# Spreading the gate-projection matmuls over the output stage of a hybrid decoder layer

### What is the reference?

```python
mod = c @ w_ada + b_ada                      # 9 rows x 4096 -> 12288
shift, scale, gate = jnp.split(mod, 3, axis=-1)
h = _rmsnorm(x, g_norm) * (1.0 + scale[:, None]) + shift[:, None]
proj = h @ w_in                              # then conv, RG-LRU and S5 branches
...
mixed = jnp.concatenate([out_a, out_b, out_c], axis=-1) @ w_out
x = x + gate[:, None] * mixed
y = _rmsnorm(x, g_final)
```

### What does the change do?

The gate slabs are no longer multiplied in four blocks of four. Behind slab c of a group come `per[c]` gate slabs: none behind 0, one behind 1, then two and one by turns behind 2 to 11, none behind 12 to 15. Each gate slab waits for its own landing. SyncE issues weight loads and gate loads by turns, one of each. The copy of the sum, the fold and the addition of the bias move one slab ahead.

```diff
@@ sync engine @@
                 for n in range(RING):
                     sp.wait_ge(w_lo_done, SLAB_O + r * RING + n + 1)
                     sp.dma_start(RAW[:, n], a["w"][SLAB_O + (r + 1) * RING + n]).then_inc(w_landed[n], 16)
-                for n in range(RING):
                     sp.wait_ge(gate_used, r * RING + n + 1)
                     sp.dma_start(ADA2[:, n], a["ada"][2 * ADA_J * SPG + (r + 1) * RING + n]).then_inc(
                         gate_landed[n], 16)
@@ tensor engine @@
             pe.wait_ge(c_back, 16)
+            per = [0, 1] + [2, 1] * 5 + [0] * 4
             with pe.Fori(0, N_O) as j:
+                n = 0
                 for c in range(SPG):
                     if c % 2 == 0:
                         pe.wait_ge(mix_lo_done, c // 2 + 1)
                     slab(SLAB_O + j * SPG, c, KT, Q_O + j, H_HI, H_LO, T)
-                    if c in GATE_AT:
-                        turn = GATE_AT.index(c)
-                        for n in range(RING):
-                            pe.wait_ge(gate_landed[n], 64 * j + 16 * (turn + 1))
-                        for n in range(RING):
-                            for kk in range(2):
-                                k = 2 * (RING * turn + n) + kk
-                                r = 32 * (k % 4)
-                                last = mm(A0[0][r:r + 32, :], CT[:, k, :], ADA2[:, n, kk, :], start=k < 4,
-                                          stop=k >= KT - 4)
-                            last.then_inc(gate_used, 1)
-                    if c == 14:
+                    for _ in range(per[c]):
+                        pe.wait_ge(gate_landed[n % RING], 64 * j + 16 * (n // RING + 1))
+                        for kk in range(2):
+                            k = 2 * n + kk
+                            r = 32 * (k % 4)
+                            last = mm(A0[0][r:r + 32, :], CT[:, k, :], ADA2[:, n % RING, kk, :], start=k < 4,
+                                      stop=k >= KT - 4)
+                        last.then_inc(gate_used, 1)
+                        n += 1
+                    if c == 13:
                         pe.wait_ge(gacc_out, j + 1)
                         pe.wait_ge(gmod_done, j + 1)
@@ scalar engine, group_o @@
-                for c in range(AHEAD, SPG + (1 if last_group else AHEAD)):
-                    if c < SPG or not last_group:
-                        hi(nb, c)
-                    if c == 16:
+                for c in range(AHEAD, SPG if last_group else AHEAD + SPG):
+                    hi(nb, c)
+                    if c == 15:
                         act.wait_ge(gate_used, 16 * (j + 1))
                         fn(ACC2[:], A0[0][:], ACT.Copy).then_inc(gacc_out, 1)
@@ vector engine, group_o @@
-                    if c == 17:
+                    if c == 16:
                         dve.wait_ge(gsel_done, j + 1)
```

More of the change, by code:

```diff
@@ L289, in build @@
         MIX_AT = (6, 8, 11, 13)
-        GATE_AT = (2, 6, 10, 13)
         FIN_DVE = 6
```

### What does the profiler show before the change?

How to read it: one execution, slowest core, us unless ns; L and a number is a source line. 1 busy time by engine, 2 the same in 40 slices (tenths; PEclk the granted TensorE clock), 3 DMA queues, 4 the chain that set the end, 5 groups by cost and what they waited for, 6 DMA issues and landing times.

```text
span 2129.1 us, 36851 instructions
## 1 busy us (share of the span) xinstructions
PE 1998.4 (94%) x13066; PEld 1728.7 (81%) x13066; DVE 1050.7 (49%) x1324; ACT 799.5 (38%) x1075; POOL 433.9 (20%) x501
## 2 busy tenths in 40 slices
PE   2887999999999998999989999999999999999994
PEld 0111777778999997989989899999988899899893
DVE  3812233333447677666677555555653333333334
ACT  3001223233234444444435545547563223332232
POOL 0000000000107765867667100000000000000001
PEclk9999999999999999999999999999999999999997
DMA  7999999998544434334433444354557867777663
GB/s 310 410 410 379 339 335 350 348 328 293 183 138 129 136 117 132 129 112 132 140 112 125 171 147 165 129 182 131 171 196 262 294 249 282 261 267 287 246 237 138
DMA packets 129150, 473.89 MB, mean 223 GB/s; under 512 B 14640, under 2 KB 15472, under 8 KB 128960
## 3 DMA queue, kind: packets, MB, share of 16 engines
q1 hardware_dynamic: 122256, 445.70, 58.2%
q0 software_dynamic: 4816, 18.10, 2.5%
q10 hardware_dynamic: 2016, 9.42, 1.1%
HBM read 463.09 MB, written 10.07 MB: 222 GB/s over the span
## 4 chain that ended last, share of the span: by engine, by line
PE 74%; POOL 7%; DMA 7%; issue 5%; DVE 4%; ACTq 1%; ACT 1%; SPq 0%; POOLq 0%; DVEq 0%
PE m L377 22%; PE m L379 21%; PE m L378 21%; DMA ada_ring<-in_ada 6%; PE aux L395 4%; PE aux L502 3%; POOL s_tmpp L1263 1%; POOL s_tmpp L1260 1%; PE aux L483 1%; DVE x L1187 1%; POOL cos L1221 1%; POOL s_h__105 L1259 1%; POOL sin L1219 1%; DMA ada_ring_x<-in_ada 1%; DVE w_lo L836 1%
## 5 line engine op out<-in xcount | busy, mean ns | idle before, releaser
L377 PE MATMUL m<-h_hi,w_hi 128*128 128x320 f32 x3584 | 1129.0, 315 | 4.4 <-DVE w_lo L836 4.3
L379 PE MATMUL m<-h_hi,w_lo 128*128 128x320 f32 x3584 | 1109.9, 310 | 0.0
L378 PE MATMUL m<-h_lo,w_hi 128*128 128x320 f32 x3584 | 1109.6, 310 | 0.0
L836 DVE TENSOR_TENSOR w_lo<-w_raw,w_hi 128x1024 fp32r<-128x1024 f32 x456 | 576.7, 1278 | 825.6 <-ACT w_hi L531 824.2
L531 ACT ACTIVATE w_hi<-w_raw 128x1024 fp32r<-128x1024 f32 x456 | 478.1, 1056 | 875.7 <-PE m L379 575.7
L377 PEld LDWEIGHTS m<-h_hi,w_hi 128*128 128x128 f32 x3584 | 675.3, 188 | 104.0 <-issue 91.8
L378 PEld LDWEIGHTS m<-h_lo,w_hi 128*128 128x128 f32 x3584 | 675.9, 189 | 0.8
L379 PEld LDWEIGHTS m<-h_hi,w_lo 128*128 128x128 f32 x3584 | 675.2, 188 | 0.0
L395 PE MATMUL aux<-ada_ring,c_T 128*32 128x512 f32 x512 | 124.6, 633 | 25.0 <-DMA ada_ring<-in_ada 25.0
L395 PEld LDWEIGHTS aux<-ada_ring,c_T 128*32 128x32 f32 x512 | 17.7, 111 | 125.7 <-DMA ada_ring<-in_ada 122.3
L395 PE MATMUL aux<-ada_ring_x,c_T 128*32 128x512 f32 x512 | 70.3, 612 | 3.6 <-DMA ada_ring_x<-in_ada 3.6
(11 more groups left out here) (237 smaller groups left out, 1534.5 us busy)
## 6 DMA issues: line engine op xcount, KB each, us to landing
w_raw<-in_w SPq DMA_DIRECT2D x456, 512.0 KB, 4.4
ada_ring<-in_ada SPq DMA_DIRECT2D x128, 512.0 KB, 9.0
ada_ring_x<-in_ada SPq DMA_DIRECT2D x128, 512.0 KB, 6.0
gate_ring<-in_ada SPq DMA_DIRECT2D x128, 512.0 KB, 5.8
x<-in_x ACTq DMA_DIRECT2D x1, 5120.0 KB, 16.7
x<-in_x POOLq DMA_DIRECT2D x8, 640.0 KB, 5.0
out_y<-x SPq DMA_DIRECT2D x7, 640.0 KB, 3.0
part_b<-part_b POOLq DMA_DIRECT2D x4, 688.0 KB, 6.2
```

The source lines that it names most:

```text
L377: mm(out, w_hi, hi[:, k, :], start=k == k0, stop=False)
L378: mm(out, w_hi, lo[:, k, :], start=False, stop=False)
L379: last = mm(out, w_lo, hi[:, k, :], start=False, stop=k == k0 + nk - 1)
L836: tt(W_LO[:, c % RING], RAW[:, c % RING].rearrange("p (k n) -> p k n", k=2), W_HI[:, c % RING].bitcast(F32), SUB).then_inc(w_lo_done, 1)
```

### What were the times without the change?

| | before |
|---|---|
| median of 3 runs | 2130.53 us (2130.06 to 2130.66) |
| the profiled execution: its time, its span | 2130.66 us, 2129.1 us |
| granted TensorE clock, mean over the span | 0.982 |
| busy share of the span: PE, DVE, ACT, POOL | 94%, 49%, 38%, 20% |
| chain that ended last: TensorE, of it the gate products (L502) | 74%, 3% |
| gate products: matmuls, mean of one, TensorE's idle time before them on DMA | 512, 613 ns, 4.0 us |
| gate loads: count, KB each, median from issue to landing | 128, 512.0, 5.8 us |

### What was expected?

TensorE was taken to bound the output stage; a group's gate products rise from 8.2 to 10.6 us, 2.35 us more, 18.8 us over eight groups, with no net first-group change, giving 2149.3 us, range 2143 to 2156 us.

### Did it help?

New time over old: 1.0154, so slower.

The changed kernel takes 2162.7 us (median of 4 runs, 2161.74 to 2164.5) against 2130.3 us for the kernel before beside it (2128.73 to 2130.66, 4 runs): ratio 1.0154, 95% interval 1.014 to 1.0169. It is 32.4 us slower where 18.8 us had been forecast, and lies above the forecast range.

A forecast was written before the change was run, and what follows sets the result against it.

The forecast's parts named there:

- the price of a visit with one slab: Gate products on TensorE: 0.43 us per slab plus 0.34 us fixed, so one slab alone would take 0.77 us.
- a visit has a fixed price: Gate products on TensorE: each visit costs a fixed 0.34 us for going into the narrow matmuls and back.
- no net change in the first group: First group on TensorE: the 4.0 us wait moves one slab earlier, keeps about its length; no net change counted.
- the new order of loads: Gate loads: at least two slabs, about 8 us, from free buffer to use against 5.8 us landing; few new waits.
- the earlier fold: Fold and copy of the gate sum, moved earlier: claimed to be off the path; no separate size given.
- strongest way to a faster kernel: Small visits' fixed part hides behind neighbouring matmuls; losing first wait's 4.0 us and 1.8 us gives 2124.7 us; faster 0.02.

### Why was the forecast right in direction and too small?

**The main cause.** A visit is one run of gate products between ordinary matmuls, and it holds one, two or four slabs. The products of the gate slabs use weights of 128x32 and write 32 rows each, so one k-tile occupies one of four 32-wide column groups of TensorE (the product goes to rows 32 x (k mod 4)). A slab has two k-tiles and fills two groups; its neighbour fills the other two, and both run at the same time. In the changed kernel six of eleven visits in a group carry a single slab. The trace shows that such a visit lasts 1.18 us and one with two slabs 1.19 us, so the single ones leave half the groups idle and pay the full time. A group pays 13.0 us for its gate products instead of 8.2 us. Its measured length went from 65.4 to 70.2 us, and the whole kernel from 2130.3 to 2162.7 us. With each product of a slab cut into two of 256 columns, so that a single slab fills all four groups, a visit with one slab fell from 1.18 to 0.77 us and the group from 70.2 to 67.7 us, though there were twice as many matmuls.

The trace shows the groups at work. These are stretches of 0.4 us at the start of a visit in the changed kernel, with one slab and with two (us, then busy time and number of the gate products' matmuls and weight loads, granted clock, DMA share, GB/s):

```profile
1647.80:1648.20 0.40, 0.39 (x2) 0.14 (x4) 1.00 0.00 0
1652.50:1652.90 0.40, 0.40 (x4) 0.16 (x8) 1.00 0.91 369
```

Of the four matmuls of one slab two run at first, side by side, and the other two start at 1648.26 us. Of the eight matmuls of two slabs four run at first and the other four start at 1652.96 us. Both visits are two rounds, 0.45 us apart; the one with a single slab fills each round by half.

The weight loads show the same. These are the loads (PEld) of a four-slab block in the kernel before, start us, length us, and the idle time in front in brackets:

```profile
1648.98 0.16 PEld L502 LDWEIGHTS aux<-gate_ring,c_T 128*32 128x32 f32 x8 [0.19 <-issue]
1649.44 0.13 PEld L502 LDWEIGHTS aux<-gate_ring,c_T 128*32 128x32 f32 x4 [0.30 <-issue]
1649.87 0.13 PEld L502 LDWEIGHTS aux<-gate_ring,c_T 128*32 128x32 f32 x4 [0.30 <-issue]
1650.83 0.19 PEld L377 LDWEIGHTS m<-h_hi,w_hi 128*128 128x128 f32 x1 [0.84 <-issue]
```

Eight loads, those of two slabs, come in one go of 0.16 us; the next ones come in fours, with 0.30 us of idle time before each four. They keep the pace of rounds of four and not of single products. This stood in the trace of the kernel before.

The Trainium skill's page TensorE: Matmul & The Clock Gate, in its part on packing small matmuls, gives the span of a pack as the length of one matmul plus about 4 ns for each further tile. The trace agrees that the number of groups in use hardly matters: 1.05 us of matmuls with two groups in use, 1.06 us with four. In this trace the starts within a round lie 7 ns apart, and a visit of 1.05 us holds two rounds, so its length is not that of one matmul (0.62 us).

**The step that failed: the price of a visit with one slab.** The forecast drew a straight line through the prices of four slabs (2.06 us) and two slabs (1.20 us), 0.34 us for a visit and 0.43 us for a slab, and read 0.77 us off it for one slab. Both points were even numbers of slabs, in which every column group is filled; the line says nothing of odd ones. The price goes by pairs: 0.33 us for the visit and 0.86 us for each pair begun, as visits with one, two and four slabs show it; three were not run. Six single visits at 0.41 us too little, over eight groups, are 19.7 us: 18.8 us forecast and 19.7 us missed are 38.5 us, and the groups' 8 x 4.8 us are 38.3 us.

**The step that held: a visit has a fixed price.** Going into the narrow matmuls and back costs about 0.33 us, whatever the visit holds. The forecast's 0.34 us for this was right. Eight visits of two slabs in place of four visits of four lengthened a group from 65.4 to 66.7 us, that is 1.3 us for four further visits, 0.33 us each. The Trainium skill's page TensorEngine Tiling (Array Packing), under Key Properties, says that a change of the tiling mode drains TensorE; the trace agrees with a price at each change, and shows 0.24 us between the starts of the last ordinary matmul and the first gate product where 0.147 us is usual.

**A smaller step that missed: no net change in the first group.** The forecast let TensorE's wait for the first gate loads keep its length. It shrank from 4.0 to 1.7 us, because the first slab's landing is awaited alone, and the granted clock of the 75 us that hold the first group rose from 0.95 to 0.98. From the issue of the first gate load to the first fold (the first matmuls on the gate sum) it took 1633.9 - 1572.2 = 61.7 us before and 1632.7 - 1572.8 + 3.5 = 63.4 us after, where the 3.5 us are one slab, since the fold comes one slab sooner. So the changed kernel lost 1.7 us there and not 4.8 us, and 3.1 us of the 38.3 us were given back. The remaining 2.8 us down to the 32.4 us of the medians are not traced: the two profiled executions differ by 35.9 us of span, and single executions of the changed kernel by up to 2.8 us.

**What held besides.** After the first group TensorE waited for no gate load in the new order of loads. Visits of two slabs in that order lengthened a group by 1.3 us, which the four further visits account for, so the order itself cost nothing that shows. And the earlier fold cost nothing: with four blocks of four put back and everything else of the change but the order of the loads kept, the kernel took 2126.52 us beside 2127.39 us for the kernel before, and a group 65.4 us. The forecast's strongest way to a faster kernel, small visits whose fixed price hides behind the neighbouring matmuls, did not occur: each further visit cost 0.33 us.

### What carries over to other kernels?

Before small matmuls that use part of TensorE's columns are spread among large ones, see which column groups each portion fills: here a portion that fills two of four costs as much as one that fills all, 1.18 us against 1.19 us. A price read off visits of two and of four must not be extended to one without that. Every further change between wide and narrow matmuls costs as well, here 0.33 us, so such work is best gathered in few visits, and in wholes of the four groups.

### What was not expected of the hardware?

Two slabs on four column groups take 1.19 us and one slab on two takes 1.18 us, so a split that doubles the number of matmuls, from four to eight in the profile's count, made a visit with one slab 0.41 us shorter. And one idle gap of 4.0 us cost more than its length: in the kernel before, the granted clock was 0.50 (1.2 GHz) from 1581.2 to 1585.0 us, the block behind the gap took 3.64 us instead of 1.85 us, and the next ordinary matmuls started 0.27 us apart instead of 0.147 us. Shorter gaps went either way: behind 1.7 us of waiting the clock fell in the changed kernel (0.76 from 1575 to 1580 us), while with eight visits of two slabs, behind waits of 1.8 and 0.3 us, it stayed at 1.00; what decides between the two is not shown.
